# An encoder layer on eight cores: convolution chunks moved between key chunks, keys normalised in pieces, one buffer slot placed elsewhere, and a first matrix step in two pieces

### What does this kernel compute?

```python
def reference(x, ...):
    h = rmsnorm(x, norm1_g)
    u = h @ w_in                                   # 512 x 2048 @ 2048 x 5120
    a_out = conformer_conv_group(u[..., :2 * CONV_CH], ...)
    b_out = dilated_attention_group(u[..., 2 * CONV_CH:], q_norm_g, k_norm_g)
    x = x + jnp.concatenate([a_out, b_out], axis=-1) @ w_out
    h2 = rmsnorm(x, norm2_g)
    return x + conv_ffn(h2, w_up, ffn_dw_w, ffn_dw_b, w_down)

def conformer_conv_group(u_a, conv_dw_w, conv_dw_b, conv_ln_g, conv_ln_b):
    a = u_a[..., :CONV_CH] * jax.nn.sigmoid(u_a[..., CONV_CH:])
    a = depthwise_conv_seq(a, conv_dw_w, conv_dw_b)      # 31 taps
    return jax.nn.silu(layernorm(a, conv_ln_g, conv_ln_b))
```

### What was edited?

The first four value and gate chunks go behind the second key chunk of the second half of heads (`k[1][1]`), the next four behind `k[1][2]`, and `k[1][3]` comes last. So the token quarters are read for the last time in another order. The second half's key rows are squared and summed block by block as they leave PSUM, and scaled head by head; side work is moved to other unit numbers. The distance and log-count tables get an address and a transfer of their own, behind the first eight chunks; a slot (`S_TABLES`) lies over them, `q_rows` and the last raw tokens. The slot `S_EXTRA`, used once, becomes `S_PLAIN`, used again and again, and `S_PROBS_END` is gone. The first half chunk is split and multiplied one 128-row tile at a time, and one more warm-up matmul is issued. Cut to its core:

```diff
-WARM_UP = 6
+WARM_UP = 7
...
-    plan = k[0][0:3] + q[0][0:2] + [k[0][3]] + q[0][2:] + [k[1][0]] + q[1] + k[1][1:]
-    for kg in range(4):
-        plan += [value[0][kg], gate[0][kg]]
+    plan = k[0][0:3] + q[0][0:2] + [k[0][3]] + q[0][2:] + [k[1][0]] + q[1] + [k[1][1]]
+    plan += [value[0][0], gate[0][0], value[0][1], gate[0][1], k[1][2]]
+    plan += [value[0][2], gate[0][2], value[0][3], gate[0][3], k[1][3]]
...
-S_KEYS, S_MIXED, S_PROBS, S_PROBS_END, S_CONV = range(S_TOKENS + 8, S_TOKENS + 13)
-
-S_EXTRA, S_SPARE = S_CONV + 1, S_CONV + 2
+S_KEYS, S_MIXED, S_PROBS, S_PLAIN, S_TABLES, S_CONV = range(S_TOKENS + 8, S_TOKENS + 14)
+
+S_SPARE = S_CONV + 1
 SLOTS = S_SPARE + 1
 
-FREED = {S_KEYS: 52, S_MIXED: 59, S_PROBS: 2 * C_OUT - 4, S_PROBS_END: 2 * C_OUT - 4, S_CONV: 2 * C_OUT - 7,
-         S_EXTRA: 2 * C_MIX, S_SPARE: 2 * C_MIX + 1}
+FREED = {S_KEYS: 55, S_MIXED: 61, S_PROBS: 2 * C_OUT - 4, S_CONV: 2 * C_OUT - 7,
+         S_TABLES: 58, S_PLAIN: 2 * C_MIX, S_SPARE: 2 * C_MIX + 1}
...
-        if slot in (S_EXTRA, S_SPARE):
+        if slot == S_SPARE:
...
+        place_slot(S_TABLES, o)
+        last_x_raw = place("x_raw3", [P, 4, S], F32, o)[0]
+        tables, o = place("score_tables", [P, 2 * S], F32, o)
+        q_rows, o = place("q_rows", [P, C], F32, o)
...
-        extra_at = o = r + 4 * KEYS * KC * HB * QROWS
-        h_plain, o = place("h_plain", [P, DT, GROWS], F32, o)
-        e = place_slot(S_PROBS_END, place_slot(S_PROBS, r))
+        e = place_slot(S_PROBS, r)
         gate_act, e = place("gate_act", [P, KC * ROWS], F32, e)
         gated, e = place("gated", [P, KC * ROWS], F32, e)
         square_out, e = place("square_out", [P, NCOL], F32, e)
-        o = max(o, e)
+        assert e <= o
+        h_plain, e = place("h_plain", [P, DT, GROWS], F32, o)
+        o = max(e, place_slot(S_PLAIN, o))
...
-        CONV = {50: 1, 52: 1, 53: 1, 54: 1, 56: 1, 57: 1, 58: 1, 59: 1, 60: 1, 64: 4, 65: 3,
+        CONV = {50: 1, 53: 1, 54: 1, 55: 1, 56: 1, 57: 1, 58: 1, 59: 1, 60: 1, 61: 1, 62: 1, 64: 3, 65: 2,
                 66: 2, 67: 1, 68: 1, 69: 2, 70: 5, 71: 5}
-        TABLES = {22: (0, ACT.Exp), 46: (1, ACT.Sigmoid), 49: (2, ACT.Exp), 62: (3, ACT.Sigmoid)}
+        TABLES = {28: (0, ACT.Exp), 44: (1, ACT.Sigmoid), 50: (2, ACT.Exp), 62: (3, ACT.Sigmoid)}
         Q_END = [unit_after("q", j) for j in range(2)]
-        Q_TURN = [27, 36]
+        Q_TURN = [27, 42]
         Q_SCALE = [Q_END[0] + 1, Q_END[1] + 1]
-        K_SQUARE, K_PREP, K_ROOT, K_SCALE, K_TURN = (13, 38), (16, 42), (17, 43), (17, 45), ((25, 26), (49, 50))
-        SCORE = [[28, 29, 30, 31], [51, 53, 55, 57]]
-        PROBS = [[30, 31, 33, 35], [54, 56, 58, 60]]
+        K_SQUARE, K_PREP, K_ROOT, K_SCALE, K_TURN = 13, (16, 47), (17, 48), (17, 47), ((25, 26), (51, 52))
+        SCORE = [[28, 30, 32, 36], [53, 55, 57, 59]]
+        PROBS = [[32, 34, 36, 37], [56, 58, 60, 62]]
...
+                elif slot == S_TABLES:
+
+                    sp.wait_ge(bias_ready, HEADS)
+                    sp.wait_ge(q_turned, 2)
...
-            sp.dma_start(con[:], consts).then_inc(const_in, 16)
+            sp.dma_start(con[:], consts[:, 0:K_KEPT]).then_inc(const_in, 16)
+
+            sp.wait_ge(x_squared, DT // 2)
+            sp.wait_ge(h_low_ready, DT)
+            sp.dma_start(tables[:], consts[:, K_KEPT:]).then_inc(tables_in, 16)
...
+            def first_high(j):
+
+                act.wait_ge(first_in, 16)
+                at = slice(NCOL * j, NCOL * (j + 1))
+                activate(w_high[:, 0, at], raw(0)[:, at], ACT.Copy).then_inc(w_high_ready if j else first_high_ready, 1)
...
+            x_high(0)
+            first_high(0)
+            first_high(1)
+            for u in range(1, LEAD):
...
+                            if b:
+                                act.wait_ge(k_rows_ready, KEYS + blk + 1)
+                                activate(k_sq[:, blk, :], k_rows[:, blk, :], ACT.Square).then_inc(k_squared, 1)
...
+            def first_low(j):
+
+                dve.wait_ge(w_high_ready if j else first_high_ready, 1)
+                at = slice(NCOL * j, NCOL * (j + 1))
+                v.tensor_tensor(w_low[:, 0, at], raw(0)[:, at], w_high[:, 0, at].bitcast(F32), ALU.subtract
+                                ).then_inc(w_low_ready if j else first_low_ready, 1)
...
+                if b and u == K_PREP[b]:
+
+                    for blk in range(KEYS):
+                        at = slice(HB * blk, HB * (blk + 1))
+                        dve.wait_ge(k_squared, blk + 2)
+                        made = small_inc(v.tensor_reduce(head_sums[:, N_K1, at], k_sq[:, blk, :].rearrange(
+                            "p (h n) -> p h n", n=P), AXIS.X, ALU.add))
+                    dve.wait_ge(small_step, made)
+                    mean_from(N_K1, head_sums[:, N_K1, :], P, KEYS * HB, 1.0 / P, RMS_EPS)
...
+                if b and u == K_SCALE[b]:
+
+                    finish_root(N_K1, P, KEYS * HB)
+                    roots = root[:, N_K1, :].rearrange("p (b h) -> p b h", h=HB)
+                    for hh in range(HB):
+                        rows = k_rows[:, :, P * hh:P * (hh + 1)]
+                        v.tensor_tensor(rows, rows, roots[:, :, hh:hh + 1].broadcast_to([P, KEYS, P]), ALU.mult
+                                        ).then_inc(k_scaled, 1)
...
-                        pe.wait_ge(k_scaled, b + 1)
+                        pe.wait_ge(k_scaled, 2 + hh if b else 1)
...
+                elif u == 0:
+
+                    for j in range(KC // 2):
+                        pe.wait_ge(w_low_ready if j else first_low_ready, 1)
+                        pe.wait_ge(h_low_ready, j + 1)
+                        wh, wl = (w[:, 0, NCOL * j:NCOL * (j + 1)] for w in (w_high, w_low))
+                        for blk in range(KEYS):
+                            at = slice(P * blk, P * (blk + 1))
+                            mm(acc[:, blk, :], h_high[:, j, at], wh, start=j == 0, stop=False)
+                            mm(acc[:, blk, :], h_high[:, j, at], wl, start=False, stop=False)
+                            done = mm(acc[:, blk, :], h_low[:, j, at], wh, start=False, stop=False)
```

More of the change, by code:

```diff
@@ L111 @@
 K_ID = 0
-K_DIST = K_ID + P
-K_LOGN = K_DIST + S
-K_MEAN = K_LOGN + S
+K_MEAN = K_ID + P
 K_GMASK = K_MEAN + 1
@@ L117 @@
 K_SUM = K_QMASK + 1
-K_ALL = K_SUM + QROWS
+K_KEPT = K_SUM + QROWS
+K_DIST = K_KEPT
+K_LOGN = K_DIST + S
+K_ALL = K_LOGN + S
 SLOPES = [-2.0 ** (-8.0 * (h + 1) / HEADS) for h in range(HEADS)]
@@ L222, in hybrid_encoder_layer @@
         par, o = place("channel_params", [P, P_ALL], F32, 0)
-        con, o = place("constants", [P, K_ALL], F32, o)
+        con, o = place("constants", [P, K_KEPT], F32, o)
         qk_gain, o = place("qk_gain", [P, 1], F32, o)
@@ L288, in hybrid_encoder_layer @@
         square_out, e = place("square_out", [P, NCOL], F32, e)
-        o = max(o, e)
+        assert e <= o
+        h_plain, e = place("h_plain", [P, DT, GROWS], F32, o)
+        o = max(e, place_slot(S_PLAIN, o))
         r = o
-        x_raw.append(place("x_raw3", [P, 4, S], F32, r)[0])
-        q_rows, o = place("q_rows", [P, C], F32, r)
-        q_high, o = place("q_high", [P, HEADS, QROWS], F32R, o)
+        x_raw.append(last_x_raw)
+        q_high, o = place("q_high", [P, HEADS, QROWS], F32R, r)
         q_low, o = place("q_low", [P, HEADS, QROWS], F32R, o)
-        mix_high, e = place("mix_high", [P, DT, QROWS], F32R, place_slot(S_EXTRA, extra_at))
-        attn_rows = [place("attn_rows0", [P, NCOL], F32, e)[0]]
-        assert e + 4 * NCOL <= o
+        mix_high, o = place("mix_high", [P, DT, QROWS], F32R, r)
+        first_attn_rows, o = place("attn_rows0", [P, NCOL], F32, o)
+        attn_rows = [first_attn_rows]
         hid, e = place("hidden_parts", [P, 2, KC, 2 * ROWS], F32R, r)
@@ L338, in score, with probs_bank @@
         def score(b):
-            return acc[:, KEYS - 1, :] if b else side[:, 0, :]
+            return acc[:, KEYS - 1, :] if b else turn[:, 0, :]
+        def probs_bank(b, hh):
+            return turn[:, (hh + 1) % 2 if b else 1, :]
         ident = con[:, K_ID:K_ID + P]
@@ L354, in flat_tiles @@
             return t.rearrange("p (t n) -> p t n", n=ROWS)
-        gain_in, params_in, const_in, res_in = sem("gain_in"), sem("params_in"), sem("const_in"), sem("res_in")
+        gain_in, params_in, const_in, tables_in, res_in = (sem(n) for n in (
+            "gain_in", "params_in", "const_in", "tables_in", "res_in"))
         x_in = [sem(f"x_in{k}") for k in range(DT // 2)]
-        first_in, last_in, tables_ready, zeros_ready = (sem(n) for n in (
-            "first_in", "last_in", "tables_ready", "zeros_ready"))
+        first_in, last_in, tables_ready, zeros_ready, first_high_ready, first_low_ready = (sem(n) for n in (
+            "first_in", "last_in", "tables_ready", "zeros_ready", "first_high_ready", "first_low_ready"))
         w_arrived = [sem(f"w_arrived{k}") for k in range(SLOTS)]
@@ L490, in fetch @@
```

(62 more changed lines are left out.)

### Where does the old version spend its time?

One profiled execution on the slowest core, in us unless ns is written; L12 is line 12 of the kernel. 1 busy time (PEld: TensorE's weight loads), 2 busy tenths in 40 slices (PEclk: granted clock), 3 DMA queues, 4 the chain that ended last, 5 costly groups with the idle time before them and its releaser, 6 DMA issues.

```text
span 684.0 us, 8561 instructions; the slowest of 8 cores (679.2 to 684.0 us)
## 1 busy us (share of the span) xinstructions
PE 644.8 (94%) x3046; PEld 428.7 (63%) x3046; DVE 557.3 (81%) x826; ACT 542.9 (79%) x891; POOL 0.2 (0%) x4
## 2 busy tenths in 40 slices
PE   7999999999998999999989999999998988889877
PEld 4877768764497996555556666666555545445544
DVE  4795964586789438899899999999987979887986
ACT  4876574676799767799989999999878778788885
POOL 0000000000000000000000000000000000000000
PEclk9999999999999999999999999999999999999999
DMA  8985573199999999999999999999999999999992
GB/s 238 335 283 185 185 245 124 66 306 342 341 341 338 330 332 339 317 338 340 337 347 335 335 327 342 341 342 342 334 341 339 338 344 343 336 331 340 344 333 77
DMA packets 29959, 208.10 MB, mean 304 GB/s; under 512 B 3483, under 2 KB 3483, under 8 KB 5531
## 3 DMA queue, kind: packets, MB, share of 16 engines
q1 hardware_dynamic: 29917, 207.56, 90.3%
HBM read 207.02 MB, written 0.52 MB: 303 GB/s over the span
## 4 chain that ended last, share of the span: by engine, by line
PE 41%; DMA 31%; DVE 15%; ACT 9%; issue 3%; SPq 0%; ACTq 0%
DMA w_raw<-w_up_dram 25%; DVE w_low L867 11%; PE acc L1176 6%; PE acc L1178 6%; PE acc L1177 6%; DMA w_raw<-w_down_dram 5%; ACT w_high L556 4%; PE acc L1336 4%; PE side L1176 3%; PE side L1178 3%; PE side L1177 3%; PE side L1387 3%; ACT tap_products L556 2%; PE acc L1419 2%; ACT up_conv L556 1%
## 5 line engine op out<-in xcount | busy, mean ns | idle before, releaser
L867 DVE TENSOR_TENSOR w_low<-w_raw,w_high 128x1024 fp32r<-128x1024 f32 x344 | 405.4, 1220 | 71.5 <-ACT w_high L556 69.1
L556 ACT ACTIVATE w_high<-w_raw 128x1024 fp32r<-128x1024 f32 x344 | 352.1, 1062 | 81.2 <-PE acc L1178 32.9
L1176 PE MATMUL side<-w_high,h_high 128*66 128x512 f32 (+1 forms) x416 | 166.1, 399 | 9.7 <-DVE w_low L867 9.5
L1177 PE MATMUL side<-w_low,h_high 128*66 128x512 f32 (+1 forms) x416 | 163.7, 393 | 0.0
L1178 PE MATMUL side<-w_high,h_low 128*66 128x512 f32 (+1 forms) x416 | 163.6, 393 | 0.0
L1176 PEld LDWEIGHTS side<-w_high,h_high 128*66 128x66 f32 (+1 forms) x416 | 57.5, 138 | 57.5 <-DVE w_low L867 25.1
L1419 PE MATMUL acc<-w_high,hidden_parts 128*128 128x512 f32 x176 | 74.2, 422 | 12.3 <-DVE w_low L867 12.1
L1178 PEld LDWEIGHTS side<-w_high,h_low 128*66 128x66 f32 (+1 forms) x416 | 57.5, 138 | 38.7
L1177 PEld LDWEIGHTS side<-w_low,h_high 128*66 128x66 f32 (+1 forms) x416 | 57.7, 139 | 33.1
L1419 PE MATMUL acc<-w_low,hidden_parts 128*128 128x512 f32 x176 | 69.2, 393 | 0.0
L1419 PEld LDWEIGHTS acc<-w_high,hidden_parts 128*128 128x128 f32 x176 | 33.0, 188 | 33.7 <-DVE w_low L867 26.2
(11 more groups left out here) (148 smaller groups left out, 683.7 us busy)
## 6 DMA issues: line engine op xcount, KB each, us to landing
w_raw<-w_up_dram SPq DMA_DIRECT2D x88, 1024.0 KB, 31.7
w_raw<-w_down_dram SPq DMA_DIRECT2D x43, 1024.0 KB, 32.9
w_raw<-w_in_dram SPq DMA_DIRECT2D x39, 1024.0 KB, 13.2
w_raw<-w_out_dram SPq DMA_DIRECT2D x16, 1024.0 KB, 22.1
x_raw<-x_t_dram SPq DMA_DIRECT2D x8, 512.0 KB, 14.6
w_raw<-x_tok_dram SPq DMA_DIRECT2D x4, 1024.0 KB, 26.7
w_raw<-w_in_dram SPq DMA_DIRECT2D x2, 512.0 KB, 7.4
w_raw<-w_down_dram SPq DMA_DIRECT2D x2, 512.0 KB, 28.2
```

The costliest lines, as they stand in the source:

```text
L556: return nc.scalar.activation(*args, **kwargs)
L867: v.tensor_tensor(w_low[:, n % SPLITS, :], raw(u // 2)[:, HALF * half:HALF * (half + 1)], w_high[:, n % SPLITS, :].bitcast(F32), ALU.subtr ...
L1176: mm(bank, high(j), wh, start=first and j == 0, stop=False)
L1177: mm(bank, high(j), wl, start=False, stop=False)
```

### What were the times without the change?

| what | value |
|---|---|
| times of three runs | 684.97, 683.06 and 716.07 us; median 684.97 |
| the profiled execution | 685.77 us, span of its slowest core 684.0 us |
| other cores | spans 679.2 to 682.7 us, granted clock 0.994 to 0.999 |
| busy over the span | PE 94%, DVE 81%, ACT 79% |
| DMA | 208.10 MB in all, a mean of 304 GB/s |

### What was predicted before the run?

Compute was taken to bound the kernel up to 450 us, and transfers from there to the end. The terms 4.5 + 1 + 1 - 1.5 gave 5 us off, 685 to about 680 us, 80% range 670 to 688.

### What happened to the run time?

New time over old: 1.011, so slower.

The changed kernel took 692.27 us (691.31 to 692.89, four runs), and the kernel before 683.06, 684.97 and 686.03 us: a ratio of 1.011, 95% interval 1.0091 to 1.0129. The change is slower by 1.1%, clear of the noise, and the time lies outside the range of 670 to 688 us.

A forecast was written before the change was run, and what follows sets the result against it.

The forecast's parts named there:

- TensorE is fully busy, so the order of the work there is free: While value and gate chunks await their turn (DMA share 0.31, 0.32), total PE work sets the pace; 27.4 us DMA unused.
- The transfers fill the gap, then the queue runs dry near 245 us: About six chunks, roughly 18 us of transfer, move into the early DMA gap; new idle time appears at 235 to 252 us.
- 4.5 us can be moved forward before the queue is dry: At 235 to 252 us chunks land after 10.5 us against 6.0 us with an almost empty queue: 4.5 us gain.
- The first half chunk by tiles gives 1 us: Halving the 1.24 us subtraction ahead of the first products, and likewise the copy, makes compute about 1 us earlier.
- Convolution groups put earlier may give 1 us: Putting convolution groups earlier was claimed to give perhaps another 1 us.
- The last key chunk's normalisation costs 1 to 2 us: This normalisation, now followed by short plain units, costs 1 to 2 us, entered as 1.5 us in the sum.
- The way to the other side: Key chain, scores and convolution crowd plain units; compute 8 us later at 245 us, end 688 us; slower by over 2%: 0.03.

### Why was the prediction wrong?

The forecast was 680 us, 5 us less than before.

**The main cause.** The change makes the kernel 7 us slower because it hangs the scores and the softmax of three of the first four heads on short value and gate units. With the scores of the second and third head moved onto the two long key units that follow, that of the fourth onto the unit right behind them, the turns of the four heads' probabilities moved to match, and everything else of the change kept, the kernel took 684.98 us against 692.27 us, as much as the kernel before (ratio 1.000, 0.9989 to 1.0011). In the changed kernel TensorE waits 3.16 us at 115 to 118 us for the first head's turned (transposed) probabilities and then runs for six microseconds at a granted clock of 0.50, 1.2 instead of 2.4 GHz, which costs an estimated 3 us more, half of the six. The sum of 6.2 us agrees with the 6.6 us that the slowest core loses ahead of the plain units: from a turn of key heads to the first plain product it takes 67.4 us, and 60.8 us with the heads moved. The other cores take 66.5 to 67.2 us and 60.8 to 60.9 us.

**"TensorE is fully busy, so the order of the work there is free": this step failed.** It read a busy TensorE as a sum that any order leaves as it is. But a key unit gives VectorE and ScalarE 5.5 us for one split (24 matmuls, 0.23 us apart), and a value or gate unit of six matmuls gives them 1.4 us, while one split costs VectorE 1.22 us and ScalarE 1.04 us. A head's maximum and next bias (0.68 us each) on VectorE and its exponential and scaling (0.72 us each) on ScalarE come on top, and the two engines wait for each other: at 107 to 115 us VectorE waits twice 1.74 us for ScalarE's high parts, and ScalarE 0.96 and 0.99 us for VectorE's maximum and inverse sum.

**"The transfers fill the gap, then the queue runs dry near 245 us": right.** The DMA share rose from 0.32 to 1.01 at 120 to 140 us and fell from 1.00 to 0.52 and 0.59 at 220 to 260 us, which is 17.8 us of new idle time where some 18 us of transfer were to be moved.

**"4.5 us can be moved forward before the queue is dry": mis-sized, it was 1 to 2.5 us.** The estimate took 10.5 us from issue to landing, less 6.0 us for a lone chunk, as slack. With the kernel before delayed by 8.75 us of compute, by 40 extra matmuls whose output nothing reads, the time rose by 7.4 us (5.8 to 9.3 us by the interval), so 1.4 us was absorbed; in the means over the eight cores compute was 8.1 us later and the span 5.6 us longer, which makes 2.5 us. And the changed kernel, as late (259.13 against 258.80 us) but with the transfers moved forward, took 692.27 us against 692.25 us. The time from issue to landing was no measure of slack here: in the changed kernel it was 10.8 us at 235 to 252 us with the DMA idle for 0.48 of the time. So moving the transfers gained next to nothing, and the end follows the place of compute at about 250 us: over six kernels it came 432.9 to 434.8 us behind the start of the last `v` products. What carries the lateness from 260 us on is not separated: at 300 to 400 us of the kernel before the DMA share was 1.00, and VectorE was busy for 94.8 of 100 us.

**"The first half chunk by tiles gives 1 us": about 0.6 us, and not shown to be its doing.** TensorE began the turn of the first two key heads at 88.14 us instead of 88.78 us (0.7 us earlier in the mean over the cores). The turn of the third and fourth came 1.25 us earlier, at 91.46 instead of 92.71 us, but 0.6 us of that is a shorter wait between the two, 0.89 instead of 1.49 us. No run puts this part back alone.

**"Convolution groups put earlier may give 1 us": open.** From the first rows product to the last `v` products the changed kernel took 61.9 us and the kernel before 62.7 us; no run moves these groups alone.

**"The last key chunk's normalisation costs 1 to 2 us": mis-sized, the stretch it falls in grew by 3 to 4 us.** From the first plain product to the first rows product the kernel before took 34.3 us (153.1 to 187.4), the changed one 38.3 us (158.9 to 197.2), and 38.2 us with the heads moved; over all cores these are 34.2 to 34.3, 37.4 to 38.3 and 37.4 to 38.2 us. The trace puts 2.5 us of it on a wait for the last head's probabilities, with a granted clock of 0.66 behind it on the slowest core. Whether the normalisation itself is the reason is not shown, and what would take this part away stays open: with the row splits two units later a wait of 4.06 us stood ahead of the rows stage, and the time stayed at 692.97 us.

With the heads moved, the forecast gain of 5 us was still missing (684.98 us). A slack of 1 to 2.5 us in place of 4.5 us, and a plain stretch longer by 3 to 4 us in place of 1 to 2 us, take up about as much.

**The way to the other side came true in its number, and in part in its mechanism.** It put the scores and the key chain into the plain units, compute 8 us late at 245 us, and 688 us. Compute was 9.1 us late, but 5.8 us of that arose before the first plain product, in the value and gate units that are still split, and the plain units added 4.0 us. Its 688 us also left some 5 us to be absorbed, where 1 to 2.5 us were. Its chance was put far too low, since the density of side work per unit was named but never divided by the length of a unit.

### What carries over to other kernels?

When work for other engines hangs on steps of TensorE, reordering the steps moves that work too: for each stretch, divide the VectorE and ScalarE time by the TensorE time of its steps, and add what TensorE's clock loses behind a wait. A DMA share of 1.00 does not say that transfers set the end; delay compute by a known amount and see how much of it comes out at the end. Filling an idle stretch of DMA gained next to nothing here, because the transfers then stood idle for about as long before compute had come far enough to free the next buffers.

### What did the runs show of the hardware?

On the slowest core of the changed kernel a wait of 3.16 us was followed by 6 us at a granted clock of 0.50, so that this wait cost about twice its length. All eight cores had a wait of 2.5 us at about 190 us: behind it the granted clock over 191 to 197 us was 0.72 to 0.85 on five of them and 1.00 on three, so the same wait did not always bring the low clock. A wait of 1.49 us at 91 us in the kernel before was followed by none (clock 1.00 at 80 to 100 us). The Trainium skill (TensorE: Matmul & The Clock Gate, HAM oscillation — how this bites in real kernels) tells of waits for DMA that leave the next tile at the low clock; the low clock behind the wait of 3.16 us agrees, though these waits were for VectorE and ScalarE.

A transfer of 1 MB took 6.9 us to land with three issued in 15 us, and 10.8 us in a stretch in which the DMA share was 0.52.
